# The normalisation boundaries of a two-layer decoder trunk rewritten, four output tiles per x tile in two first pairs

**Profiler page.** How to read it: one execution, slowest core, us unless ns; L and a number is a source line. 1 busy time by engine, 2 the same in 40 slices (tenths; PEclk the granted TensorE clock), 3 DMA queues, 4 the chain that set the end, 5 groups by cost and what they waited for, 6 DMA issues and landing times.

```text
span 1595.3 us, 28250 instructions
## 1 busy us (share of the span) xinstructions
PE 1556.2 (98%) x10550; PEld 1543.1 (97%) x10550; DVE 1039.8 (65%) x1569; ACT 705.1 (44%) x1041; POOL 674.8 (42%) x698
## 2 busy tenths in 40 slices
PE   7999999999999999999899999999999999999997
PEld 7999998999999999999899999999999989999997
DVE  6555436999876655535785553389997666555366
ACT  5333334445455433434653333354555554334335
POOL 2755203498331655501256550046963217554010
PEclk9999999999999999999999999999999999999998
DMA  6444432444433444542334453334444325345320
GB/s 212 158 158 169 173 125 81 160 156 155 138 131 120 166 158 145 211 145 79 121 133 156 136 205 145 115 107 158 147 154 150 126 102 183 140 174 191 135 79 34
DMA packets 51754, 228.53 MB, mean 143 GB/s; under 512 B 3681, under 2 KB 3809, under 8 KB 47329
## 3 DMA queue, kind: packets, MB, share of 16 engines
q1 hardware_dynamic: 51104, 225.16, 40.2%
q10 hardware_dynamic: 576, 2.39, 0.4%
HBM read 224.49 MB, written 3.04 MB: 143 GB/s over the span
## 4 chain that ended last, share of the span: by engine, by line
PE 86%; DVE 7%; issue 3%; ACT 2%; POOL 1%; DMA 0%; DVEq 0%; SPq 0%; POOLq 0%; ACTq 0%
PE ps L376 28%; PE ps L377 28%; PE ps L378 28%; DVE x_lo L939 2%; DVE ssq L910 1%; DVE w_lo_sb L898 1%; POOL f L1422 1%; PE ps L450 1%; PE ps L442 1%; DVE ga L932 1%; PE ps L501 1%; ACT w_hi_sb L612 0%; DVE gb L932 0%; DVE ssq L907 0%; DMA h<-in_x 0%
## 5 line engine op out<-in xcount | busy, mean ns | idle before, releaser
L376 PE MATMUL ps<-x_hi,w_hi_sb 128*128 128x320 f32 x2432 | 760.2, 313 | 23.2 <-DVE w_lo_sb L898 10.9
L377 PE MATMUL ps<-x_lo,w_hi_sb 128*128 128x320 f32 x2432 | 753.0, 310 | 0.0
L378 PE MATMUL ps<-x_hi,w_lo_sb 128*128 128x320 f32 x2432 | 753.0, 310 | 0.0
L898 DVE TENSOR_TENSOR w_lo_sb<-raw,w_hi_sb 128x1024 fp32r<-128x1024 f32 (+1 forms) x389 | 558.6, 1436 | 263.4 <-ACT w_hi_sb L612 261.9
L612 ACT ACTIVATE w_hi_sb<-raw 128x1024 fp32r<-128x1024 f32 (+1 forms) x388 | 429.8, 1111 | 562.9 <-PE ps L378 536.7
L376 PEld LDWEIGHTS ps<-x_hi,w_hi_sb 128*128 128x128 f32 x2432 | 458.1, 188 | 33.5 <-issue 13.9
L377 PEld LDWEIGHTS ps<-x_lo,w_hi_sb 128*128 128x128 f32 x2432 | 458.4, 189 | 0.2
L378 PEld LDWEIGHTS ps<-x_hi,w_lo_sb 128*128 128x128 f32 x2432 | 457.9, 188 | 0.0
L376 PE MATMUL ps<-mid_hi,w_hi_sb 128*128 128x320 f32 x704 | 217.4, 309 | 0.0
L377 PE MATMUL ps<-mid_lo,w_hi_sb 128*128 128x320 f32 x704 | 217.4, 309 | 0.0
L378 PE MATMUL ps<-mid_hi,w_lo_sb 128*128 128x320 f32 x704 | 217.4, 309 | 0.0
(11 more groups left out here) (160 smaller groups left out, 1379.2 us busy)
## 6 DMA issues: line engine op xcount, KB each, us to landing
raw<-in_w_f_up SPq DMA_DIRECT2D x87, 1024.0 KB, 5.2
raw<-in_w_f_dn SPq DMA_DIRECT2D x32, 1408.0 KB, 6.0
raw<-in_w_gate SPq DMA_DIRECT2D x24, 1024.0 KB, 5.2
raw<-in_w_out SPq DMA_DIRECT2D x12, 1024.0 KB, 5.2
raw<-in_w_glu SPq DMA_DIRECT2D x8, 1024.0 KB, 5.1
raw<-in_w_short SPq DMA_DIRECT2D x8, 1024.0 KB, 5.2
raw<-in_w_wo SPq DMA_DIRECT2D x8, 1024.0 KB, 5.2
raw<-in_w_pg SPq DMA_DIRECT2D x8, 1024.0 KB, 5.1
```

The source lines that it names most:

```text
L376: pe.matmul(out, whi, rhs_hi, start=start, stop=False, skip_group_check=True)
L377: pe.matmul(out, whi, rhs_lo, start=False, stop=False, skip_group_check=True)
L378: return pe.matmul(out, wlo, rhs_hi, start=False, stop=stop, skip_group_check=True)
L898: dve.tensor_tensor(w_lo_sb[:, j, 0:n], raw[:, j, 0:n], w_hi_sb[:, j, 0:n].bitcast(F32), ALU.subtract).then_inc(w_lo, 1)
```

**Starting point.**

| what | us |
|---|---|
| device time, median of three | 1597.5 |
| the profiled execution's own time | 1597.19 |
| its span in the profile | 1595.3 |
| TensorE busy (matmuls) | 1556.2 (98%) |
| VectorE busy / ScalarE busy / GpSimd busy | 1039.8 / 705.1 / 674.8 |
| granted TensorE clock: 746 to 760 us, 788 to 795 us, 795 to 803 us (1 is 2.4 GHz) | 1.00, 0.63, 0.90 |
| boundary b1 of layer 1: last product ends, first product with x starts, spread of the next norm starts | 245.98, 252.26, 269.51 |
| the same, VectorE's wait between the inverse and the step / a weight split on ScalarE, on VectorE | 0.97 / 1.05, 1.22 |

**Computes.**

```python
h = h + 0.5 * rmsnorm(swiglu(rmsnorm(h, g_f1_pre), gate, up, down), g_f1_post)   # D_FF = 2816
h = h + rmsnorm(mixer(rmsnorm(h, g_mix_pre)), g_mix_post)                        # pooling, two convolutions, gates, w_o
h = h + 0.5 * rmsnorm(swiglu(rmsnorm(h, g_f2_pre), ...), g_f2_post)
gate = sigmoid(rmsnorm(h, g_ple_pre) @ w_ple_gate)
h = h + rmsnorm((p @ w_ple_proj) * gate, g_ple_post)
# after both layers: y = rmsnorm(h, g_final)
```

**Modification.**

- `first_pair` multiplies both weight parts with x_hi of a tile before it waits for x_lo. For the phases glu and f2_up it takes all four output tiles per x tile (`wide = 4`), otherwise three, and the fourth behind them. The statistics of the next norm (`sums`, `spread`) move from the first pair into the second.
- For post1, post2 and post4 the sum of squares of seven tiles goes to TensorE and the eighth tile's square separately (`TAILED`), without VectorE's last add.
- VectorE makes all of h; GpSimd no longer updates h, nor makes the low weights between the layers. At b1 and b2 the fourth half's low part is made between the inverse and the step; at b4 two halves are split around the inverse.
- At b4 and the end, the step is taken from `gate`, and the gain is applied in the same instruction as the addition to h; ScalarE writes no f there.
- The filler matmuls are fp32r of 320 or 160 columns, with other counts.

```diff
+                for k in range(DT):
+                    wait_hi(k)
+                    for j in range(wide):
+                        with_hi(j, k)
                     pe.wait_ge(x_ready, xl + k + 1)
-                    for j in range(3):
-                        some(j, [k])
+                    for j in range(wide):
+                        mm = with_lo(j, k)
+                        if k == DT - 1:
+                            mm.then_inc(halves_done, 1)
+                if wide == 4:
+                    return
...
-            def keep_warm(n):
+            def keep_warm(n, cols=T):
                 for _ in range(n):
-                    pe.matmul(ps[:, FIRST_BANKS[2], 0:P], ident[:, :], ident[:, :], start=True, stop=True)
+                    pe.matmul(ps[:, FIRST_BANKS[2], 0:cols], pw_hi[:, 0:P], p_hi[:, 0:cols], start=True, stop=True)
...
+                if tailed:
+                    if name == "post4":
+                        keep_warm(WARM_ROOT)
+                    pe.wait_ge(squared, v_sq(L, name, n - 1))
+                    for t in range(3):
+                        n = min(P, T - t * P)
+                        mm = pe.matmul(ps[0:n, STATB, t:t + 1], sq[:, 1, t * P:t * P + n], ones[:, 0:1], start=False,
+                                       stop=True, skip_group_check=True)
...
-                keep_warm(WARM_SUM)
                 sums(L, "post1")
+                keep_warm(WARM_ROOT)
                 spread(L, "post1")
-                keep_warm(WARM_X)
-                first_pair(L, "glu", v_x(L, "b1", -1), "pre1")
-                pair_of_x(L, "glu", 1, v_moved(L, "glu", 4), banks_free=True)
+                keep_warm(WARM_X, T // 2)
+                first_pair(L, "glu", v_x(L, "b1", -1), (0, L, "b1"))
+                pair_of_x(L, "glu", 1, v_moved(L, "glu", 4), stat="pre1", banks_free=True, inside={(0, 5): sums, (1, 2): spread})
...
                 invert(L, post)
...
+                if n == 3:
+                    split(*nxt, 2)
+                elif n < 2:
+                    split(*nxt, 3)
                 dve.wait_ge(bc_full, v_stat(L, post))
...
-                for i in range(2, DT + 1):
-                    if i + 1 < DT:
-                        step(i + 1)
+                for i in range(2, DT):
+                    step(i)
+                    new_h(i)
                     x_low(i - 1)
...
+                for m in range(DT):
+                    if m == DT // 2:
+                        split(nxt[0], nxt[1], 1, 0)
+                    add_square(L, pre, m, None, CHASE_SQ[m])
...
-                update_h(L, 2)
-
-                if L + 1 < DEPTH:
-                    wait_alone(w_lo, v_half(L, "pg", 1, 3) + 4)
-                    for j in range(3):
-                        pool.wait_ge(w_hi, v_half(L + 1, "f1_up", 0, j))
-                        n = HALF["f1_up"]
-                        pool.tensor_tensor(w_lo_sb[:, j, 0:n], raw[:, j, 0:n], w_hi_sb[:, j, 0:n].bitcast(F32),
-                                           ALU.subtract).then_inc(w_lo, 1)
-                    update_h(L, 3)
```

More of the change, by code:

```diff
@@ L256, in v_f @@
         def v_f(L, n, m):
-            return (L * 4 + n) * DT + m + 3
+            return (L * 3 + n) * DT + m + 3
         def v_stat(L, name):
@@ L295, in trunk @@
         STEP = [ga[:, 0, :], ga[:, 1, :], gb[:, 0, :], gb[:, 1, :]]
-        CHASE_SQ = [sg[:, i, :] for i in range(RING3)] + [sq[:, i, :] for i in range(2)]
-        END_SQ = [ssq[:, :]] + [bg[:, i, :] for i in range(WT)] + [cc[:, i, :] for i in range(WT - 1)]
+        CHASE_SQ = [bg[:, i, :] for i in range(WT)] + [cc[:, i, :] for i in range(WT)]
+        END_SQ = [ssq[:, :]] + CHASE_SQ[1:]
         ENDB = 2
+        TAILED = ("post1", "post2", "post4")
         @block.sync
@@ L381, in wait_half, with pair_of_x @@
                 pe.wait_ge(w_lo, v_half(L, ph, pair, j) + 4)
-            def pair_of_x(L, ph, pair, moved0, between={}, stat=None, banks_free=False, xl=None):
+            def pair_of_x(L, ph, pair, moved0, between={}, stat=None, banks_free=False, xl=None, inside={}):
                 for j in range(4):
@@ L393, in pair_of_x @@
                             pe.wait_ge(x_ready, xl + k + 1)
+                        if (j, k) in inside:
+                            inside[j, k](L, stat)
                         mm = products(ps[:, j, 0:T], j, k * P, x_hi[:, k, :], x_lo[:, k, :], k == 0, k == DT - 1)
@@ L397, in pair_of_x, with first_pair, wait_hi, with_hi @@
                         between[j](L, stat)
[L399 to L406, removed]
-                for j in range(3):
-                    wait_half(L, ph, 0, j)
-                for k in range(half):
-                    pe.wait_ge(x_ready, xl + k + 1)
-                    for j in range(3):
-                        some(j, [k])
+            def first_pair(L, ph, xl, new_hi):
+                def wait_hi(k):
+                    n, at, b = new_hi
+                    if k == 0:
+                        pe.wait_ge(x0_hi, at * 4 + n + 1)
+                    else:
+                        pe.wait_ge(xhi_ready, v_xhi(at, b, k))
+                def with_hi(j, k):
+                    w = slice(k * P, (k + 1) * P)
+                    out = ps[:, FIRST_BANKS[j], 0:T]
+                    pe.matmul(out, w_hi_sb[:, j, w], x_hi[:, k, :], start=k == 0, stop=False, skip_group_check=True)
+                    pe.matmul(out, w_lo_sb[:, j, w], x_hi[:, k, :], start=False, stop=False, skip_group_check=True)
+                def with_lo(j, k):
+                    return pe.matmul(ps[:, FIRST_BANKS[j], 0:T], w_hi_sb[:, j, k * P:(k + 1) * P], x_lo[:, k, :],
+                                     start=False, stop=k == DT - 1, skip_group_check=True)
+                wide = 4 if ph in ("glu", "f2_up") else 3
+                for j in range(wide):
+                    wait_half(L, ph, 0, j)
+                if ph == "f2_up":
+                    pe.wait_ge(f_out, v_f(L, 1, DT - 1))
+                for k in range(DT):
+                    wait_hi(k)
+                    for j in range(wide):
+                        with_hi(j, k)
+                    pe.wait_ge(x_ready, xl + k + 1)
+                    for j in range(wide):
+                        mm = with_lo(j, k)
[3 more added lines that the diff above has]
+                    return
                 wait_half(L, ph, 0, 3)
@@ L416, in first_pair @@
                     pe.wait_ge(proj_act, (L + 1) * (DT - PROJ_DVE))
[L417 to L429, removed]
-            def keep_warm(n):
+                for k in range(DT):
+                    mm = products(ps[:, FIRST_BANKS[3], 0:T], 3, k * P, x_hi[:, k, :], x_lo[:, k, :], k == 0, k == DT - 1)
+                mm.then_inc(halves_done, 1)
+            def keep_warm(n, cols=T):
                 for _ in range(n):
-                    pe.matmul(ps[:, FIRST_BANKS[2], 0:P], ident[:, :], ident[:, :], start=True, stop=True)
+                    pe.matmul(ps[:, FIRST_BANKS[2], 0:cols], pw_hi[:, 0:P], p_hi[:, 0:cols], start=True, stop=True)
             def sums(L, name):
                 n = WT if name == "ln" else DT
+                tailed = name in TAILED
                 pe.wait_ge(summed, v_sq(L, name, n - 1))
                 for t in range(3):
-                    mm = pe.matmul(ps[:, STATB, t:t + 1], ssq[:, t * P:(t + 1) * P], ones[:, 0:1], start=True, stop=True)
+                    mm = pe.matmul(ps[:, STATB, t:t + 1], ssq[:, t * P:(t + 1) * P], ones[:, 0:1], start=t == 0,
+                                   stop=not tailed, skip_group_check=True)
+                if tailed:
[6 more added lines that the diff above has]
+                                       stop=True, skip_group_check=True)
                 mm.then_inc(stat_full, 1)
@@ L497, in last_sums @@
                 for m in range(DT):
+                    if m:
+                        keep_warm(1)
                     pe.wait_ge(squared, v_sq(DEPTH, None, m))
@@ L509, in _ @@
                 else:
-                    first_pair(L, "f1_up", L * NX, None)
-                pair_of_x(L, "f1_up", 1, v_moved(L, "f1_up", 4), banks_free=True)
+                    first_pair(L, "f1_up", L * NX, (3, L - 1, "b4"))
+                pair_of_x(L, "f1_up", 1, v_moved(L, "f1_up", 4), banks_free=True,
+                          inside={(0, 5): sums, (1, 2): spread} if L else {(1, 2): spread})
                 with pe.Fori(2, PAIRS["f1_up"]) as i:
@@ L559, in _ @@
                     mm.then_inc(halves_done, 1)
-                keep_warm(WARM_SUM)
                 sums(L, "post2")
+                keep_warm(WARM_ROOT)
                 spread(L, "post2")
-                keep_warm(WARM_X)
-                first_pair(L, "f2_up", v_x(L, "b2", -1), "pre2")
-                pair_of_x(L, "f2_up", 1, v_moved(L, "f2_up", 4), banks_free=True)
+                keep_warm(WARM_X, T // 2)
+                first_pair(L, "f2_up", v_x(L, "b2", -1), (1, L, "b2"))
```

(129 more changed lines are left out.)

16 lines of the change are left out of this document (5 added, 11 removed).

**Forecast.** TensorE was taken to bound the kernel, short of work only at seven boundaries and the end. Gains of 8 + 3 + 6.2 + 1.5 + 0.7 = 19.4 us of 1597.5 gave a forecast of 1579 us, between 1571 and 1589.

**Outcome.** New time over old: 0.9963, so close to no change.

The changed kernel takes 1591.39 us (median of five, 1590.2 to 1592.83) against 1597.34 in the same series: a ratio of 0.9963, 95% interval 0.9951 to 0.9974. It is 6 us faster, where about 18 were forecast. The profiled execution took 1590.2 us, its span is 1588.4.

What follows compares the result with a forecast made beforehand.

Steps and rivals of the forecast that it cites:

- The hole at b1 and b2: Behind the first down projection, a 6.3 us hole: last add gone 0.5 us, x_hi about 0.2 sooner, split costs 0.3 back.
- The wait for the next weights: After a four-tile first pair: all four weight slots come free only at the end, so the second pair waits 2.0 us.
- Net 2.0 us at each of four such boundaries: 8: Boundaries like the one behind the first down projection: 2.0 us gained at each of four, 8 us in all.
- its rival, 1607 us: Slower case: shorter filler work lets the clock fall at all seven boundaries, about 4 us each, 1607 us; slower: 0.05.
- Four tiles against three: First pair of products with x: about 2.7 us of stalls nearly vanish with four tiles per x tile.
- The gate boundary, 1.5 us each: Gate boundary, filled by projections up to its first product: 1.5 us gained at each of two, 3 us.
- Between the layers, 6.2 and 1.5 us: Layer boundary, 12.6 us: without GpSimd's delay and the clock's fall, 6.3 us to first product; gains 6.2, and 1.5 behind.
- The end, 0.7 us: At the kernel's very end: a gain of 0.7 us.

**Why the prediction was wrong.**

**Main cause.** The kernel became 6.0 us faster (1597.34 to 1591.39 us) where 18 were forecast. The change gains 1.8 us in the hole at each of four boundaries (b1 behind the first feed-forward and b2 behind the mixer, in both layers) and 3.1 us at and behind b4, the boundary between the layers. It gives much of this back, since with four output tiles per x tile all four weight slots come free only with the last products. The next pair's first half must then be split (1.06 us on ScalarE, 1.23 on VectorE) while TensorE idles for 2.0 us, and in most cases the clock then falls to half (0.52 granted) for 10 to 12 products, another 1.5 us. Shown by two edits: with three tiles per x tile and nothing else changed the kernel took 1577.2 us instead of 1591.4; with filler matmuls over the same idle time it took 1587.6 us, so 3.8 us are the clock's part.

Four terms of the forecast missed. In the profiled executions the four boundaries b1 and b2 brought 2.95 us in all where 8 were forecast, the boundary between the layers 3.1 instead of 7.7, the two gate boundaries 0.7 instead of 3, and the end cost 0.6 us instead of gaining 0.7.

**The hole at b1 and b2: right.** The forecast had products start with x_hi alone, the last add left out, and 0.3 us given back for the split in the chain, about 1.6 us in all. The hole went from 6.44 us to 4.62, a gain of 1.82. The three parts were not measured one by one.

**The wait for the next weights: right, but a part of its price was missing.** The forecast had 2.0 us of idle time before the second pair; 2.03 was measured. The step that failed is "Net 2.0 us at each of four such boundaries: 8", which has no term for the clock behind that idle time. The net was 0.47, 0.23, 1.96 and 0.29 us; the place with 1.96 is the one where the clock stayed up. The forecast kept the clock for its rival, 1607 us, and tied it to the filler in the holes. In those of b1 and b2 it held (1.00); it fell behind the idle time that the same forecast had just added. The kernel before had shown that this can happen: behind a wait of 1.80 us in the mixer its clock fell to 0.50 for 3.4 us in one layer and stayed at 1.00 in the other. Over the four executions profiled with the changed kernel's code at b1 and b2, the clock fell at 10 of 16 such places, and 10/16 x 4 x 1.5 us = 3.8 us agrees with what the filler took off the median. The Trainium skill (TensorE: Matmul & The Clock Gate, section What's actually happening) says of the slow matmuls at a kernel's start that their number differs from run to run, with the phase of the activity monitor at that start. If the same holds in the middle of a kernel, one trace can't price such a wait, and the traces here agree: the clock fell at 3, 0, 4 and 3 of four places.

**Four tiles against three: the stalls were not worth removing.** The forecast counted about 2.7 us of stalls in a first pair, nearly all to be removed by four tiles. They were: the pair's 96 products took 14.44 us (249.91 to 264.35), of which 14.1 are their own. But with three tiles and VectorE making all of h, the waits for x are so short that the stage takes 1.55 us less than with four tiles even where the clock stays up (115.07 against 116.62 us). So the fourth tile is not what gains here; the shorter waits for x go with VectorE making all of h, which was not tested by itself.

**The gate boundary, 1.5 us each: mis-sized.** At this boundary, behind the second feed-forward, TensorE works on projections until the first x is there. It brought 0.36 and 0.35 us. Before, the first product came at 752.96 us and the next norm's spread ended at 768.89; 93 products at 0.147 us and the two statistics groups (1.2 us) fill all but about 1.1 us of that, so there was little to win. In the changed kernel the moved sums wait 0.41 us for VectorE there.

**Between the layers, 6.2 and 1.5 us: mis-sized, with two causes.** It brought 2.04 and 1.04 us. Taking the work off GpSimd did end the stretched VectorE add (2.64 us before, 0.49 after), but the forecast had the next layer's splits cost nothing ahead of the sums. The last move started 2.33 us after the last product, against 0.20 us at the end of layer 2, where no weight is split. With the split of half 0 one step earlier it came 0.89 us sooner, so this much of the 2.1 us is shown to be that split's; the rest, ScalarE's high part ahead of the sigmoid among it, was not tested. The second cause is the clock: behind the idle time of 2.23 us it was 0.50 to 0.56 for the sums and the spread. With 20 filler matmuls instead of 6 there the hole was 8.4 us instead of 10.6, in one execution. By these figures 8.4 less 2.1 is 6.3 us, the forecast's own number for the hole, an estimate that no run reached.

**The end, 0.7 us: right for its first half, a cost left out in the second.** From the last product to the step it took 4.59 us instead of 5.32, a gain of 0.73. The final sum of squares then took 9.51 us instead of 8.25, with the clock falling about equally long after its start (3.3 and 3.2 us). The filler between its tiles makes them follow at 1.51 us instead of 1.24 at half clock, and doesn't keep the clock up. Together the end is about 0.6 us longer.

**What to carry to other kernels.**

When an order of products is widened so that several weight buffers are finished together, count what the next use of these buffers needs (here two splits, 2.3 us) and whether one buffer could be released early; keeping one of the four tiles back for the end covered all of it here (no wait for split weights behind the first pairs, 1577.2 us instead of 1591.4). Price every idle stretch of TensorE of about 2 us twice: once as itself and once as the clock that may fall behind it, and take that second part from several executions, not from one. When work moves off a slow engine into another's order, look for what now stands ahead of the instruction that everybody waits for.

**What was unexpected of the hardware.**

- An idle stretch of 2.0 us was enough for the clock to fall to half behind it, or not: at 10 of 16 places with the same code, each time for 10 to 12 products of 0.267 us. The mixer's idle stretch of 1.8 us, which every version of the kernel has once in each layer, did the same at 8 of 14 places in the seven profiled executions. In the kernel before, 0.63 was granted between the layers, with 3.8 us of idle time in the hole, and 1.00 behind the holes of b1, which hold filler.
- The fall does not come at a fixed distance from the idle time. At b4 one execution had the clock down as the idle time ended (785.16 us). Two others with the same idle time (2.24 and 2.23 us) still ran sums and root at full clock; the clock fell 2.2 and 2.6 us behind the idle time, about where the spread starts. Their holes were 9.03 and 9.09 us instead of 10.56.
